# The first token mixer of a two-layer trunk, spread over the feed-forward sublayers before and after it

**Profile.** How to read it: one execution, slowest core, us unless ns; L and a number is a source line. 1 busy time by engine, 2 the same in 40 slices (tenths; PEclk the granted TensorE clock), 3 DMA queues, 4 the chain that set the end, 5 groups by cost and what they waited for, 6 DMA issues and landing times.

```text
span 2543.7 us, 34857 instructions; the slowest of 8 cores (2528.7 to 2543.7 us)
## 1 busy us (share of the span) xinstructions
PE 2337.0 (92%) x11315; PEld 1057.9 (42%) x11315; DVE 1362.1 (54%) x2519; ACT 946.1 (37%) x1428; POOL 382.4 (15%) x504
## 2 busy tenths in 40 slices
PE   2899999996776999999999999999998998999997
PEld 0344444442332444444444444444443443444446
DVE  4598238317777843283347316177366684265115
ACT  2535124316325532152233315345176454342111
POOL 0000213030000300430132021000200000211111
PEclk9999999997888999999999999999999999999998
DMA  9855775662221666756766646855558565459532
GB/s 251 183 134 148 142 161 129 138 112 36 48 41 34 121 146 153 136 125 149 144 130 133 144 74 116 172 109 113 117 121 199 108 133 116 62 113 187 101 60 76
DMA packets 141312, 312.55 MB, mean 123 GB/s; under 512 B 53824, under 2 KB 56256, under 8 KB 141136
## 3 DMA queue, kind: packets, MB, share of 16 engines
q0 software_dynamic: 50400, 161.67, 39.8%
q1 hardware_dynamic: 90736, 148.67, 19.0%
HBM read 441.74 MB, written 32.29 MB: 186 GB/s over the span
## 4 chain that ended last, share of the span: by engine, by line
PE 71%; DVE 12%; DMA 5%; issue 4%; ACT 4%; SPq 3%; DVEq 0%; POOL 0%; ACTq 0%; POOLq 0%
PE ps L380 71%; DVE xT_sb L396 4%; SPq L424 3%; DMA ring<-ada_r 3%; DVE Ureg L396 2%; DVE Yreg L401 1%; DVE HB L396 1%; DMA Yd_scr<-xT_sb 1%; ACT L391 1%; DVE Yreg L396 1%; ACT rstd L391 1%; DVE consts L907 1%; DVE Ureg L401 1%; ACT Ureg L391 1%; DVE ring L499 0%
## 5 line engine op out<-in xcount | busy, mean ns | idle before, releaser
L380 PE MATMUL ps<-HA,ring 128*128 128x512 bf16 x3584 | 816.0, 384 | 65.8 <-DMA ring<-win_r 21.7
L380 PE MATMUL ps<-HB,ring 128*128 128x512 bf16 x3072 | 679.6, 380 | 7.6 <-DVE Ureg L396 4.6
L380 PE MATMUL ps<-Ureg,ring 128*128 128x512 bf16 x2720 | 618.3, 384 | 22.4 <-DVE Ureg L396 17.5
L380 PEld LDWEIGHTS ps<-HA,ring 128*128 128x128 bf16 x3584 | 346.4, 99 | 500.8 <-issue 108.5
L391 ACT ACTIVATE Ureg<-ps 128x512 bf16<-128x512 f32 (+1 forms) x416 | 245.7, 594 | 606.7 <-PE ps L380 561.8
L396 DVE TENSOR_TENSOR Ureg<-ps,Ureg 128x512 bf16<-128x512 f32 (+1 forms) x384 | 263.5, 688 | 356.0 <-PE ps L380 276.5
L380 PEld LDWEIGHTS ps<-HB,ring 128*128 128x128 bf16 x3072 | 298.9, 98 | 371.6 <-issue 18.2
L380 PEld LDWEIGHTS ps<-Ureg,ring 128*128 128x128 bf16 x2720 | 265.7, 99 | 350.3 <-issue 46.7
L391 ACT ACTIVATE Yreg<-ps 128x512 f32<-128x512 f32 (+2 forms) x200 | 115.6, 580 | 539.7 <-PE ps L380 537.3
L396 DVE TENSOR_TENSOR sqt<-ps,Yreg 128x512 bf16<-128x512 f32 (+1 forms) x153 | 101.4, 666 | 351.7 <-ACT Yreg L391 336.4
L499 DVE SCALAR_TENSOR_TENSOR ring<-ring,cond 128x1024 f32<-128x1024 f32 x128 | 160.1, 1251 | 197.3 <-DMA ring<-ada_r 196.3
(11 more groups left out here) (100 smaller groups left out, 1232.1 us busy)
## 6 DMA issues: line engine op xcount, KB each, us to landing
ring<-win_r POOLq DMA_DIRECT2D x176, 512.0 KB, 6.3
ring<-ada_r SPq DMA_DIRECT2D x128, 512.0 KB, 5.3
ring<-wout_r POOLq DMA_DIRECT2D x112, 352.0 KB, 5.0
xT_sb<-xT SPq DMA_DIRECT2D x32, 256.0 KB, 10.7
Xs_scr<-xT_sb SPq DMA_DIRECT2D x16, 512.0 KB, 7.7
ring<-glu_r POOLq DMA_DIRECT2D x16, 512.0 KB, 6.2
xT_sb<-Xs_scr SPq DMA_DIRECT2D x16, 512.0 KB, 6.2
outT<-xT_sb SPq DMA_DIRECT2D x24, 256.0 KB, 5.3
```

Source lines behind the costliest of these rows:

```text
L380: P.op("pe", lambda e: e.matmul(o.ap, l.ap, r.ap, start=start, stop=stop), reads=keys(l, r), writes=keys(o), cost=max(0.8 * l.n, r.n / 2.4 ...
```

**Old kernel.**

- median of 3 runs: 2539.68 us (2534.94 to 2830.55)
- profiled execution: 2545.69 us; span of the slowest core 2543.7 us
- spans of the 8 cores: 2528.7 to 2543.7 us, granted clock 0.968 to 0.972
- TensorE (PE) busy: 2337.0 us, 92% of the span
- VectorE (DVE) busy: 1362.1 us, 54%
- ScalarE (ACT) busy: 946.1 us, 37%
- GpSimd (POOL) busy: 382.4 us, 15%

**Computes.**

```python
# B=8, S=2048, D=1024, d_ff=2816; 2 layers of 3 sublayers each
def sublayer(x, fn, mod_k, g_pre, g_post, res_weight):
    shift, scale, gate = ...                 # rows of c @ ada_w + ada_b
    h = rmsnorm(x, g_pre) * (1.0 + scale) + shift
    y = rmsnorm(fn(h), g_post)
    return x + res_weight * gate * y

def swiglu(h, w_in, w_out):
    a, b = split(h @ w_in, 2)
    return (silu(a) * b) @ w_out

# layer 0: swiglu, mix, swiglu (layer 1: swiglu, s5_mixer, swiglu)
def mix(h):
    z = h @ ab_w_in                          # 512 pool | 512 u | 512 v columns
    y_a = pool_mixer(z[..., :512])           # causal means over 2, 4, 8, 16 rows, minus z, grouped matmul
    y_b = sgu_mixer(gelu(z[..., 512:]))      # u * (causal W_s @ layernorm(v) + b), chunks of 128 rows
    return concatenate([y_a, y_b]) @ ab_w_out
```

**Modification.** Half 0 of the mixer is computed between the groups of products of `wout(0, 1)`: `wout` calls `mid` twice per 128 output channels. Its weights are loaded into free places outside the ring (`own_w`), and its intermediates stand in `X`, which for that is stored to memory under `win(0, 1)` (`spill`) and read back later (`reload`). The output product of half 0 (`about(0)`) follows `wout(0, 1)` and stands beside the norms of half 1, which get class 0 there (`ncls`). Of half 1 the input products come next; its sums (`pool1`) and its gate are placed among the first four steps of `win(2, 0)`, and its output product and norms after the eleventh. Normalising v goes from VectorE to ScalarE with its statistics put together once for 32 groups, the squares of `about`'s output go from VectorE to ScalarE, and no pre-norm sums its squares on GpSimd any more (`PRE_CHAIN`). The constants get finer dependency tracking (`fine`).

```diff
-        return View(ap, (self.name, lo * sz, hi * sz), n, "sb", f32, abs(dims[-1][0]) * sz >= 32)
+        fine = 16 if self.name == "consts" else 1
+        return View(ap, (self.name, lo * sz * fine, hi * sz * fine), n, "sb", f32, abs(dims[-1][0]) * sz >= 32)
...
-        PRE_CHAIN = ((1, 0), (2, 1), (3, 0), (3, 1))
+        PRE_CHAIN = ()
...
-                act(q, x_at(k, p * HS + nn * 512), AF.Square, after=after)
+                act(q, x_at(k, p * HS + nn * 512), AF.Square, after=after, cls=ncls[0])
...
-        def evac(bank, j, nn, chain=False):
-            act(y_at(j, nn), PS(bank), AF.Copy, cls=0)
+        def evac(bank, j, nn, chain=False, yb=None, on_act=False):
+            y = y_at(j, nn, yb=yb)
+            act(y, PS(bank), AF.Copy, cls=0)
             acc = RS.f(nn * 2048, [[1, 512]])
             q = stat_to(chain, j, acc)
-            tt(q, PS(bank), y_at(j, nn), ALU.mult, cls=0)
+            if on_act:
+                act(q, PS(bank), AF.Square, cls=0)
+            else:
+                tt(q, PS(bank), y, ALU.mult, cls=0)
             stat(chain, j, PS(4 + nn), acc, q)
...
-        def wout(s, p, feed, each=None):
+        def wout(s, p, feed, each=None, mid=None):
...
                             mm(PS(base + nn), rb(slot, kk * 128), u_at(m, nn), start=(m == 0), stop=(m == NM - 1))
+                    if mid is not None and half == 0:
+                        mid(j * 2, 2 - base)
                 for nn in range(2):
                     evac(base + nn, j, nn, (s, p) in POST_CHAIN)
                 if each is not None:
                     each(j, [len(P.ops) - 2])
+                if mid is not None:
+                    mid(j * 2 + 1, base)
                 mod_feed(feed)
 
...
+        M_V = [(X, 0), (Y, 0)]
+        M_YC = [(X, 16384), (HA, 0)]
+        M_W = [(HB_, 0), (U, 32768)]
+        M_C = [(HB_, 8192), (U, 40704)]
+        M_BN = [(HB_, 12288), (U, 32768 + 6912)]
...
+        def mixer0_copy():
+            dma("sp", at(M_C, 1, 0, [[1, 1024]], True), at(M_C, 0, 0, [[1, 1024]], True), "m0c", bat(), 524288)
+
+        own_w = {"v": (Y, 16384, d_abv), "p": (X, 8192, d_abp), "u": (Y, 24576, d_abu)}
+        pair = [0]
+
+        def mixer0_weights(nm, i):
+            r, o, src = own_w[nm]
+            dma("pool", r.b(o + i * 4096, [[1, 2048]]), src[i], ("mw", nm, i), bat(), 1048576)
+
+        m_slots = {}
+
+        def weights(p, nm, i, off, n):
+            if p == 0:
+                r, o, _ = own_w[nm]
+                return r.b(o + i * 4096 + off * 2, [[1, n]])
+            return rb(m_slots[nm, i], off, n)
+
+        def need(p, nm, i):
+            if p == 1 and (nm, i) not in m_slots:
+                m_slots[nm, i] = ring_load(own_w[nm][2][i], 2048)
+
...
+        def abin_v(p, tcs):
+            need(p, "v", 0)
+            need(p, "v", 1)
+            for tc in tcs:
+                bank = tc % 4 if p else pair[0] + tc % 2
                 for k in range(8):
-                    mm(PS(bank), h_at(p, k, tc * 128, 128), RING.b(slots[k // 4] * 4096 + (k % 4) * 1024, [[1, 512]]), start=(k == 0), stop=(k == 7))
...
+        def v_norm(p):
+            st = lambda i: at(M_BN, p, i * 4, [[6, 32]], True)
+            mu, rs = CST.f(o_mv, [[1, 32]]), CST.f(o_ln, [[1, 32]])
+            d = CST.f(o_mv + 128, [[1, 32]])
+            tt(mu, st(1), st(4), ALU.add)
+            tt(d, st(1), st(4), ALU.subtract)
+            tt(rs, st(2), st(5), ALU.add)
+            tt(d, d, d, ALU.mult)
+            stt(rs, d, 32.0, rs, ALU.mult, ALU.add)
+            act(rs, rs, AF.Ln, scale=1.0 / 128.0, bias=EPS)
             act(rs, rs, AF.Exp, scale=-0.5, cls=-2)
+            stt(mu, mu, -0.5, rs, ALU.mult, ALU.mult)
             for tc in range(8):
                 for hd in range(4):
                     i = tc * 4 + hd
...
+                    act(vhat(p, tc, hd), at(M_V, p, tc * 2048 + hd * 512, [[1, 128]], True), AF.Identity,
+                        bias=CST.f(o_mv + i * 4, [[1, 1]]), scale=CST.f(o_ln + i * 4, [[1, 1]]))
...
+        def pool_mm(p, g, nn, dst):
+            need(p, "p", g // 2)
+            bank = (g % 2) * 2 + nn if p else pair[0] + nn
+            for k in range(8):
+                mm(PS(bank), weights(p, "p", g // 2, k * 256 + (g % 2) * 128, 128), h_at(p, k, nn * 512), start=(k == 0), stop=(k == 7))
+            act(dst, PS(bank), AF.Copy, cls=0)
+
+        def pool_out(p, g, nn, cur, a, fix=False):
+            w = (2, 4, 8, 16)[g]
+            d = lambda n: at(M_W, p, 6912 if p == 0 else 4608, [[1, n]])
+            stt(d(512), cur(0, 512), 1.0 / w, a(0, 512), ALU.mult, ALU.subtract, cls=p)
+            if fix:
+                f = cur(0, w - 1)
+                tt(f, f, CST.f(o_inv, [[1, w - 1]]), ALU.mult)
+                tt(d(w - 1), f, a(0, w - 1), ALU.subtract)
+            mm(PS(6 + nn), poolw(p, g), d(512), cls=-1)
+            act(yc(p, g, nn * 512), PS(6 + nn), AF.Identity, scale=pscale(g), cls=0)
+
+        def pool0(g, nns):
+            w = (2, 4, 8, 16)[g]
+            buf = lambda b, t, n: at(M_W, 0, b * 2304 + 64 + t * 4, [[1, n]], True)
+            for nn in nns:
+                cp(buf(0, -16, 16), halo(g), cls=0)
+                pool_mm(0, g, nn, buf(0, 0, 512))
+                cp(halo(g), buf(0, 496, 16), cls=0)
+                cur, lo = 0, -16
+                for i, sh in enumerate((1, 2, 4, 8)):
+                    if sh >= w:
+                        break
+                    lo += sh
+                    nx = 1 + i % 2
+                    tt(buf(nx, lo, 512 - lo), buf(cur, lo, 512 - lo), buf(cur, lo - sh, 512 - lo), ALU.add, cls=0)
+                    cur = nx
+                pool_out(0, g, nn, lambda t, n: buf(cur, t, n), lambda t, n: buf(0, t, n), fix=(nn == 0))
+
+        def pool1(g):
+            w = (2, 4, 8, 16)[g]
+            buf = lambda b, t, n: at(M_W, 1, b * 2304 + 64 + t * 4, [[1, n]], True)
+            edge = lambda t, n: CST.f(o_bn + 64 + t * 4, [[1, n]])
+            for nn in range(2):
+                a = lambda t, n: Y.f(16384 + g * 4096 + nn * 2048 + t * 4, [[1, n]])
+                cur = None
+                for i, sh in enumerate((1, 2, 4, 8)):
+                    if sh >= w:
+                        break
+                    nx = i % 2
+                    lo = -16 + 2 * sh - 1
+                    if i == 0 and nn == 0:
+                        cp(edge(-16, 16), halo(g))
+                        cp(edge(0, 1), a(0, 1))
+                        tt(buf(0, -15, 16), edge(-15, 16), edge(-16, 16), ALU.add)
+                        tt(buf(0, 1, 511), a(1, 511), a(0, 511), ALU.add)
+                    elif i == 0:
+                        tt(buf(0, -15, 527), a(-15, 527), a(-16, 527), ALU.add)
+                    else:
+                        tt(buf(nx, lo, 512 - lo), buf(cur, lo, 512 - lo), buf(cur, lo - sh, 512 - lo), ALU.add)
+                    cur = nx
+                pool_out(1, g, nn, lambda t, n: buf(cur, t, n), a)
...
+        def about(p, yb, feed):
...
+                    evac(base + nn, j, nn, yb=yb, on_act=True)
+                mod_feed(feed)
...
-        win(0, 1, 1.0)
         post_norm(0, 0)
         pre_norm(1, 0)
-        wout(0, 1, 1.0)
+        for m in range(NM):
+            win(0, 1, 1.0 if m < 5 else 0.25, m, m + 1)
+            if 8 <= m < 16:
+                spill(0, [m - 8], [len(P.ops) - 1])
+            if m in (12, 14):
+                mixer0_weights("v", m // 2 - 6)
+            if m in (17, 19):
+                mixer0_weights("u", (m - 17) // 2)
         mixer0_prep()
+        between = [lambda: abin_v(0, (0, 1)), lambda: abin_v(0, (2, 3)), lambda: abin_v(0, (4, 5)),
+                   lambda: (abin_v(0, (6, 7)), v_norm(0), mixer0_weights("p", 0), mixer0_weights("p", 1)),
+                   lambda: abin_u(0, (0,)), lambda: abin_u(0, (1,)), lambda: pool0(0, (0,)), lambda: pool0(0, (1,)),
+                   lambda: pool0(1, (0,)), lambda: (pool0(1, (1,)), abin_u(0, (2,))), lambda: (pool0(2, (0,)), sgu(0, (0,))),
+                   lambda: (pool0(2, (1,)), abin_u(0, (3,))), lambda: (pool0(3, (0,)), sgu(0, (1,))), lambda: pool0(3, (1,)),
+                   lambda: sgu(0, (2,)), lambda: sgu(0, (3,))]
+
+        def mid(i, base):
+            pair[0] = base
+            between[i]()
+
+        wout(0, 1, 1.5, mid=mid)
+        mixer0_copy()
+        ncls[0] = 0
         post_norm(0, 1)
         pre_norm(1, 1)
-        abin_v(0)
-        pool(0)
-        abin_u(0)
-        abin_v(1)
-        pool(1)
-        sgu(0)
-        about(0)
-        abin_u(1)
-        post_norm(1, 0)
-        sgu(1)
-        pre_norm(2, 0)
-        about(1)
-        win(2, 0, 1.0)
-        post_norm(1, 1)
-        pre_norm(2, 1)
+        ncls[0] = 1
+        reload(0, range(4))
+        about(0, U, 1.0)
+        reload(0, range(4, 8))
+        abin_v(1, range(8))
+        post_norm(1, 0, yb=U)
+        abin_u(1, range(4))
+        for g in range(4):
+            for nn in range(2):
```

(95 more changed lines are left out.)

**Effect.** New time over old: 0.9644, so faster.

The changed kernel takes 2449.4 us (median of 4 runs, 2448.38 to 2450.32) against 2538.8 us: ratio 0.9644, 95% interval 0.9632 to 0.9657, so 3.6% or about 90 us faster. The forecast was 2485 us, between 2455 and 2530.

What follows compares the result with a forecast made beforehand. TensorE sets the end around the change, with a VectorE chain staying exposed. Of 100 us lost, less 30 remaining, 10 for squares and about 5 for stalls, 55 us are gained: 2540 to 2485 us, 8 in 10 between 2455 and 2530.

Steps and rivals of the forecast that it cites:

- About 100 us are lost around the mixer: From 580 to 840 us, 745 TensorE products would need 160 us; about 100 us go to idle time and clock 0.82.
- About 25 to 35 us remain lost, in a chain of norms on VectorE: Exposed norm passes, statistics and waits take perhaps 100 us against 75 us of TensorE products; 25 to 35 us stay lost.
- the writes of the next sublayer's input wait for the last mixer product: At the mixer's end, writes of the next activations must wait for its last product, and come 0.78 us apart.
- Some 5 us of stalls in the woven second matrix: Mixer products woven into the second matrix product would stall, taking about 5 us off the gain.
- Squares of four norms that GpSimd used to sum cost TensorE some 48 more products, 10 us.: Squares of four norms, no longer summed on GpSimd, add some 48 TensorE products, costing 10 us.
- The rival: clock near 0.62 through the exposed stretch and woven products waiting for banks, 2560 us.: Half-idle TensorE gets clock near 0.62 while woven products wait for bank evacuation: 2560 us; no separate chance given.

**Why the prediction was right on the mechanism and too small in size.**

The main cause of the gain is the overlap: work that VectorE bounds was taken out of the stretch around the mixer and laid under first and second matrix products that leave VectorE mostly free. That stretch, from the first weight load of `wout(0, 1)` to that of `wout(2, 0)`, took 501.7 us before and 416.3 after, 85.4 us less. With both moves undone (the first half of the mixer listed again behind `wout(0, 1)`, the second half's sums, gate and output product ahead of `win(2, 0)`) and most of the rest of the change kept, it took 486.7 us, so 70.4 of the 85.4 us came back, and the kernel stood at 0.9902 of the time before instead of 0.9644. Undone alone, the first half's move costs 38 us and the second half's 38 us.

The forecast of 2485 us, at least 2455, was higher than the 2449.4 us measured. Its sum was 100 us lost around the mixer, less 30 that stay lost, less 10 for more products, less 5 for stalls: a gain of 55 us. Measured by the same count it is 116 lost before, less 26 after, less about 3 for 12 more products in the stretch: 87 us on the slowest cores (85.4 in the median of the cores); and about 6 us came from the sublayers behind it. Two steps failed, the size of the first term and the sign of the third; the rest was a little too cautious. Point by point:

- *About 100 us are lost around the mixer.* This term was too small: it was 116 us. The prediction counted the 64 gate products, a quarter as wide as the others, at the full 0.215 us, which hides 64 × 0.75 × 0.215 = 10 us of loss, and its window from 580 to 840 us left out the other 6 us.
- *About 25 to 35 us remain lost, in a chain of norms on VectorE.* The size is right, the engine only in part. Of the 26 us lost, 21 lie from 640 to 760 us, where VectorE is busy 95 of 120 us and ScalarE, which took over the squares and the normalising of v, 101. The longest single wait of TensorE there, 4.1 us up to 660 us, is for ScalarE, which first wrote eight tiles of the mixer's input (5.75 us), while VectorE stood idle from 657.7 to 667.3 us. In the second pass of norms the chain is on VectorE, as said: it works from 707 to 721 us without a gap, and ScalarE's squares wait for it. That the writes of the next sublayer's input wait for the last mixer product is not what the records show: that product ended at 713.7 us, and the first write began at 716.3 us, right behind the normalising pass on VectorE that it reads (to 716.2 us).
- *Some 5 us of stalls in the woven second matrix.* About right: from 472 to 620 us TensorE's waits add up to 1.1 us, at clock 1.00; by the count of products some 4 us are lost, which are part of the 26.
- *"Squares of four norms that GpSimd used to sum cost TensorE some 48 more products, 10 us."* This is the step that failed by its sign. The products do run, and yet the stretch from the loads of `wout(2, 0)` to those of `wout(3, 0)`, which holds 24 of them, became 5.9 us shorter (470.3 to 464.4 us). With the sums alone put back on GpSimd it took 471.3 us. The term priced an instruction count on a busy TensorE and overlooked what GpSimd's additions do to VectorE: the two passes of the post-norm, which scale the output and add it to x, go from 744 and 689 ns to 909 and 914 ns in the mean, and TensorE waits 13.5 us that it does not wait without them, nearly all for the Silu and the multiplication that empty the banks of the first matrices. That the slower passes are what delays these two was read from the order of the work, not tried by itself. The Trainium skill, page "SBUF — State Buffer", section "SBUF: two separate sides", says that VectorE and GpSimd share a port pair, which a VectorE operation with two inputs in SBUF takes only against a GpSimd operation that reads SBUF. The rows agree: the two slowed passes have two SBUF inputs, and only among those that ran beside a GpSimd addition are there longer ones (1178 and 1104 ns in the mean, the others 743 and 688); the multiplication with one input in PSUM keeps its 688 to 691 ns.
- *The rival: clock near 0.62 through the exposed stretch and woven products waiting for banks, 2560 us.* It did not come about: the granted clock from 620 to 740 us was 0.94.

So of the 38 us by which the sum of 55 fell short of 87 and 6, 16 are the loss before, 13 the squares (10 us of cost forecast, 3 of cost and 6 of gain measured), and 9 what stayed lost (26 instead of 35). With these three as measured the forecast would have been near 2447 us.

Why the places in memory are not the main cause is worth a line, since it was the strongest rival. In the kernel before, the mixer's v had to wait until the norms had left the buffer that both use: from 580 to 605 us TensorE issued only the 16 statistics products of the norm. With the new place for v and the old order that gap is filled, but VectorE still has to do the norms, the statistics of v, the sums and the gate of that stretch, and the idle time appears 25 us later. The places are what allows the weave; of the gain in the mixer the new place of v, the shift of squares and v to ScalarE, the classes and the finer tracking of the constants together keep 501.7 − 486.7 = 15 us. These were not tried one by one. The weights outside the ring and the first half's own scratch went back together with its move, so their share of its 38 us was not measured; the second half's 38 us came with all places kept.

**What to carry to other kernels.**

Where a stretch is bounded by a side engine, count that engine's work in the stretch: here new buffers alone mostly moved the hole, and the gain came from carrying the work under a stage where that engine has room. Price a shift of work between engines by both sides: a few more products on TensorE can be cheaper than the slowdown that additions on GpSimd bring to VectorE passes with two SBUF operands. In loss estimates count columns, not instructions.

**What the runs showed of the hardware.**

GpSimd additions and VectorE passes with two SBUF inputs slow each other when they run at the same time. With the sums of four norms put back on GpSimd, the two passes that met an addition took 1178 and 1104 ns in the mean instead of 743 and 688, over all 909 and 914 ns. GpSimd's additions of the same size took 1.14 us in the mean where no VectorE operation with two SBUF inputs ran, and up to 1.99 us beside one.

A hole also lowers the granted clock. With the sums, gate and output product of the mixer's second half put back ahead of `win(2, 0)`, TensorE waited 10.5 us for VectorE; in the 40 us around that, in which it issued 42 products, the mean granted clock was 0.54, nearly all of it at the lower level, 1.2 GHz. What that costs: with the mixer's first half put back behind `wout(0, 1)`, eight products of 512 columns took 3.57 us at the lower level, and sixteen took 3.61 us at 2.4 GHz.
